# The last semaphore wait of an operation, carried by the operation instead of by an instruction of its own

## The diff under test

Operations that are a single instruction on VectorE, ScalarE or GpSimd are marked `single`. For those the emitter takes the last of the waits that it would have placed and attaches it to the compute instruction; the waits ahead of it stay separate instructions. Matmul groups, transposes and DMA issues keep all their waits separate. The order of the operations and what they compute are untouched.

```diff
-    def add(self, eng, fn, reads=(), writes=(), tag="", cost=0.3):
+    def add(self, eng, fn, reads=(), writes=(), tag="", cost=0.3, single=False):
         op = Op(eng, fn, tag)
         op.cost = cost
+        op.single = single
...
                 for op in per[e]:
+                    pend = []
                     for d in op.deps:
                         s, v = done(d)
                         if waited.get(id(s), 0) >= v:
                             continue
                         waited[id(s)] = v
+                        pend.append((s, v))
+                    fused = None
+                    if op.single and not op.is_dma and pend:
+                        fused = pend.pop()
+                    for (s, v) in pend:
                         engine.wait_ge(s, v)
...
                         ins = op.fn(engine)
+                        if fused is not None:
+                            ins._wait_ge(fused[0], fused[1])
                         if op.needed:
                             ins.then_inc(esem[e], 1)
...
         def tt(eng, out, in0, in1, op, R, W):
-            return P.add(eng, lambda e: e.tensor_tensor(out=out, in0=in0, in1=in1, op=op), R, W, cost=ecost(eng, fsz(out)))
+            return P.add(eng, lambda e: e.tensor_tensor(out=out, in0=in0, in1=in1, op=op), R, W, cost=ecost(eng, fsz(out)), single=True)
... (the same for ts, stt, act, cp, memset, red and recip)
```

More of the change, by code:

```diff
@@ L30 @@
 class Op:
-    __slots__ = ("eng", "fn", "deps", "is_dma", "res", "dval", "needed", "mval", "tag", "cost", "idx", "sched", "fin", "crit", "start", "name", "is_bar")
+    __slots__ = ("eng", "fn", "deps", "is_dma", "res", "dval", "needed", "mval", "tag", "cost", "idx", "sched", "fin", "crit", "start", "name", "is_bar", "single")
     def __init__(self, eng, fn, tag=""):
@@ L36, in __init__ @@
         self.cost = 0.3
+        self.single = False
         self.is_bar = False
@@ L352, in ts @@
             if op1 is None:
-                return P.add(eng, lambda e: e.tensor_scalar(out=out, in0=in0, scalar1=s1, scalar2=None, op0=op0), R, W, cost=c)
-            return P.add(eng, lambda e: e.tensor_scalar(out=out, in0=in0, scalar1=s1, scalar2=s2, op0=op0, op1=op1), R, W, cost=c)
+                return P.add(eng, lambda e: e.tensor_scalar(out=out, in0=in0, scalar1=s1, scalar2=None, op0=op0), R, W, cost=c, single=True)
+            return P.add(eng, lambda e: e.tensor_scalar(out=out, in0=in0, scalar1=s1, scalar2=s2, op0=op0, op1=op1), R, W, cost=c, single=True)
         def stt(eng, out, in0, scalar, in1, op0, op1, R, W):
             return P.add(eng, lambda e: e.scalar_tensor_tensor(out=out, in0=in0, scalar=scalar, in1=in1, op0=op0, op1=op1), R, W,
-                         cost=ecost(eng, fsz(out)))
+                         cost=ecost(eng, fsz(out)), single=True)
         def act(out, in_, func, R, W, bias=0.0, scale=1.0, accum=None):
@@ L362, in act @@
             if accum is None:
-                return P.add("act", lambda e: e.activation(out=out, in_=in_, func=func, bias=bias, scale=scale), R, W, cost=c)
-            return P.add("act", lambda e: e.activation(out=out, in_=in_, func=func, bias=bias, scale=scale, accum_out=accum), R, W, cost=c)
+                return P.add("act", lambda e: e.activation(out=out, in_=in_, func=func, bias=bias, scale=scale), R, W, cost=c, single=True)
+            return P.add("act", lambda e: e.activation(out=out, in_=in_, func=func, bias=bias, scale=scale, accum_out=accum), R, W, cost=c, single=True)
         def cp(eng, out, in_, R, W):
@@ L368, in cp @@
             if eng == "act":
-                return P.add("act", lambda e: e.activation(out=out, in_=in_, func=AF.Copy), R, W, cost=c)
-            return P.add(eng, lambda e: e.tensor_copy(out=out, in_=in_), R, W, cost=c)
+                return P.add("act", lambda e: e.activation(out=out, in_=in_, func=AF.Copy), R, W, cost=c, single=True)
+            return P.add(eng, lambda e: e.tensor_copy(out=out, in_=in_), R, W, cost=c, single=True)
         def memset(eng, out, val, W):
-            return P.add(eng, lambda e: e.memset(out, val), [], W, cost=ecost(eng, fsz(out)) * 0.6)
+            return P.add(eng, lambda e: e.memset(out, val), [], W, cost=ecost(eng, fsz(out)) * 0.6, single=True)
         def red(eng, out, in_, op, R, W):
-            return P.add(eng, lambda e: e.tensor_reduce(out=out, in_=in_, axis=AX.X, op=op), R, W, cost=ecost(eng, fsz(in_)))
+            return P.add(eng, lambda e: e.tensor_reduce(out=out, in_=in_, axis=AX.X, op=op), R, W, cost=ecost(eng, fsz(in_)), single=True)
         def recip(out, in_, R, W):
-            return P.add("dve", lambda e: e.reciprocal(out=out, in_=in_), R, W, cost=ecost("dve", fsz(out), 6.0))
+            return P.add("dve", lambda e: e.reciprocal(out=out, in_=in_), R, W, cost=ecost("dve", fsz(out), 6.0), single=True)
         def mmcost(o, l):
```

## The program it belongs to

```python
def _prompt_layer(x, mem, ...):                       # x (4, 2048, 2048), w_in (2048, 7168)
    qa, ka, va, ga, qb, fb, ib, gb, qm, gm = _split_cols(x @ w_in)
    qa, ka, va = _rope(_heads(qa), pos), _rope(_heads(ka), pos), _heads(va)
    branches = [_dilated_prompt(qa, ka, va, w, d) for w, d in zip(WINDOWS, DILATIONS)]
    o_attn = _combine_dilations([br[0] for br in branches], [br[1] for br in branches])
    qh, kh, vh, logf = _hgrn_inputs(qb, fb, ib, lb)
    o_hgrn, s_fin = _hgrn_chunked(qh, kh, vh, logf, s0)
    o_mem = _mem_attend(_heads(qm), mk, mv)           # mk, mv = split(mem @ w_mem_kv)
    y = _merge(x, o_attn, ga, o_hgrn, gb, o_mem, gm, norm_g, w_out, ln_g, ln_b)
...
def _merge(...):
    z = concat([o_attn * silu(ga), rmsnorm(o_hgrn) * norm_g * silu(gb), o_mem * silu(gm)])
    r = DEEPNORM_ALPHA * x + z @ w_out
    return (r - mean(r)) * rsqrt(var(r) + LN_EPS) * ln_g + ln_b
# _sample_layer does the same for one new token of each sample, against its caches
```

## The kernel as it stood

| | |
|---|---|
| measured, median of 2 | 1716.09 us (1715.1 to 1717.07) |
| profiled execution, its own time | 1721.61 us |
| span of its slowest core (core 5) | 1720.1 us |
| spans of all cores | 1688.3 to 1720.1 us |
| TensorE matmul busy | 1201.6 us, 70% |
| VectorE / ScalarE / GpSimd busy | 781.0 (45%) / 602.4 (35%) / 610.7 us (36%) |
| VectorE / ScalarE / GpSimd instructions | 2158 / 2296 / 1274 |
| granted TensorE clock, core 5 | 0.821 |

### One profiled run, no edit

How to read it: one execution, slowest core, us unless ns; L and a number is a source line. 1 busy time by engine, 2 the same in 40 slices (tenths; PEclk the granted TensorE clock), 3 DMA queues, 4 the chain that set the end, 5 groups by cost and what they waited for, 6 DMA issues and landing times.

```text
span 1720.1 us, 30114 instructions; the slowest of 8 cores (1688.3 to 1720.1 us)
## 1 busy us (share of the span) xinstructions
PE 1201.6 (70%) x6858; PEld 676.5 (39%) x6858; DVE 781.0 (45%) x2158; ACT 602.4 (35%) x2296; POOL 610.7 (36%) x1274
## 2 busy tenths in 40 slices
PE   0489859586788712345989889899935767478883
PEld 0355434243444301223555656556522323233331
DVE  0133424343444422444454545546443474437885
ACT  0245536354554521111444444445521334310000
POOL 2125332323232313433353443534423342103334
PEclk9999979788897855556989898989957869599886
DMA  9957181816322217754550513500356580563321
GB/s 130 117 84 93 43 114 37 111 42 87 68 64 50 62 33 146 153 124 80 72 58 2 58 16 43 50 9 8 52 131 136 86 173 1 128 117 123 123 98 50
DMA packets 244679, 136.34 MB, mean 79 GB/s; under 512 B 164380, under 2 KB 232820, under 8 KB 241168
## 3 DMA queue, kind: packets, MB, share of 16 engines
q0 software_dynamic: 122336, 51.40, 25.9%
q1 hardware_dynamic: 122168, 83.02, 18.1%
HBM read 155.26 MB, written 30.53 MB: 108 GB/s over the span
## 4 chain that ended last, share of the span: by engine, by line
PE 46%; DMA 19%; issue 10%; SPq 8%; DVE 7%; POOL 5%; ACT 3%; POOLq 1%; DVEq 0%; ACTq 0%
PE psA L393 40%; SPq L415 8%; DMA rec_scr<-arena 5%; DMA z<-x_all 4%; DMA xT<-w_out 3%; POOL arena L348 2%; PE psA L401 2%; PE psB L409 2%; DMA arena<-smp_scr 2%; DVE arena L357 2%; DVE arena L376 2%; DMA arena<-rec_scr 2%; DVE arena L348 2%; PE psA L878 1%; ACT arena L369 1%
## 5 line engine op out<-in xcount | busy, mean ns | idle before, releaser
L393 PE MATMUL psA<-wbuf,xT 128*128 128x512 bf16 (+1 forms) x3328 | 652.2, 356 | 40.9 <-DMA wbuf<-w_in 17.6
L393 PEld LDWEIGHTS psA<-wbuf,xT 128*128 128x128 bf16 x3328 | 344.6, 106 | 294.1 <-issue 88.6
L348 POOL TENSOR_TENSOR arena<-arena 128x128 f32<-128x128 f32 (+6 forms) x262 | 237.4, 911 | 365.7 <-DVE arena L353 94.5
L348 DVE TENSOR_TENSOR arena<-arena 128x128 f32<-128x128 f32 (+9 forms) x535 | 208.4, 397 | 196.2 <-POOL arena L348 34.1
L363 ACT ACTIVATE arena<-arena 128x128 f32<-128x128 f32 (+5 forms) x733 | 188.4, 283 | 279.5 <-DVE arena L376 149.3
L393 PE MATMUL psA<-arena 128*128 128x128 bf16 (+1 forms) x768 | 155.3, 279 | 169.8 <-DVE arena L370 79.7
L376 DVE TENSOR_REDUCE arena<-arena 128x1 f32<-128x256 f32 (+4 forms) x236 | 133.2, 576 | 215.8 <-DMA rec_scr<-arena 171.7
L409 PE MATMUL psB<-identb,arena 128*128 128x128 bf16 x664 | 99.7, 243 | 122.2 <-ACT arena L364 58.8
L393 PEld LDWEIGHTS psA<-arena 128*128 128x128 bf16 x768 | 70.1, 107 | 238.4 <-issue 221.1
L348 POOL TENSOR_TENSOR arena<-stage,arena 128x64 f32<-128x64 f32 (+3 forms) x296 | 119.2, 418 | 95.9 <-DVE arena L348 65.1
L364 ACT ACTIVATE arena<-arena 128x256 bf16<-128x256 f32 x144 | 72.4, 503 | 218.8 <-POOL arena L373 218.0
(11 more groups left out here) (78 smaller groups left out, 1338.4 us busy)
## 6 DMA issues: line engine op xcount, KB each, us to landing
wbuf<-w_in POOLq DMA_DIRECT2D x48, 512.0 KB, 17.5
arena<-rec_scr SPq DMA_DIRECT2D x8, 1170.0 KB, 10.1
z<-x_all POOLq DMA_DIRECT2D x16, 512.0 KB, 18.4
xT<-w_out POOLq DMA_DIRECT2D x4, 2048.0 KB, 41.0
arena<-x_all SPq DMA_DIRECT2D x8, 1024.0 KB, 5.7
y<-arena SPq DMA_DIRECT2D x8, 1024.0 KB, 3.9
rec_scr<-arena SPq DMA_DIRECT2D x96, 65.0 KB, 1.7
arena<-v_scr SPq DMA_DIRECT2D x192, 32.0 KB, 1.9
```

Of the source, the lines that this page charges most:

```text
L348: return P.add(eng, lambda e: e.tensor_tensor(out=out, in0=in0, in1=in1, op=op), R, W, cost=ecost(eng, fsz(out)))
L393: ins = e.matmul(o, lhsT=l, rhs=r, start=(i == 0), stop=(i == n - 1))
```

## Measured

Faster: a run takes 1.6% less time than it did.

| | before | after |
|---|---|---|
| measured, first comparison | 1716.09 us | ratio 0.9842, 95% interval 0.9812 to 0.9871 |
| the same in us | 1716.09 | 0.9842 x 1716.09 = 1689.0 (1683.8 to 1694.0) |
| profiled execution, its own time | 1721.61 us | 1687.88 us |
| spans of the eight cores, mean | 1704.8 us | 1674.1 us |
| granted TensorE clock, median of each die | 0.833, 0.829 | 0.834, 0.837 |

The kernel is 1.6% faster, clear of the noise. In a second comparison the same pair gave 0.9868 (0.9824 to 0.9912). In some executions the cores of one die run at a lower clock and take some per cent longer; all ratios leave these out.

What follows compares the result with a forecast made beforehand. No single engine bounds the kernel: TensorE has 46% of the chain, VectorE, GpSimd and ScalarE 15%. 450 hand-overs at 0.04 us gave 18 us, adjusted to 16 us: 1716 - 16 = 1700 us, range 1680 to 1716.

Steps and rivals of the forecast that it cites:

- The saving per hand-over: Transpose on TensorE to ScalarE's copy, a 0.08 us gap: a carried wait saves 0.02 to 0.06 us, taken as 0.04.
- The number of hand-overs: VectorE, GpSimd and ScalarE pieces of the chain: 258 us less 100 us, divided by 0.35 us, about 450 hand-overs.
- met waits run in the shadow: Waits already met when the engine reaches them run during the operation before, so removing them gives nothing.
- The queue in front of TensorE: Where matmuls fill the stream, the gain only shortens TensorE's queue, costing a few of the 18 us.
- The opposite outcome: Carried waits hold the engine's start-up: each of 450 hand-overs loses 0.02 us, time 1725 us; no separate chance given.

## Review

### Why the prediction was right, and which of its terms were off

The prediction said 1700 us, with a range from 1680 to 1716, and a gain from shorter hand-overs between the small operations. The measured ratio of 0.9842 is 1689 us. The mechanism holds; that the sum came so near is in part luck, since its two factors were off in opposite directions.

**The main cause.** In the kernel before, an operation with an unmet semaphore had a separate wait instruction in front of it. When the semaphore came, the engine's sequencer (the part that takes up its instructions one after the other) first worked through that instruction, and through every other wait that stood behind it, and only then did the operation start. Where the operation carries the wait that ends its idle time, that step is gone. For 165 pairs of dependent VectorE operations the gap fell from 104 to 34 ns, and for 173 pairs on ScalarE from 92 to 32 ns. The proof goes in both directions: with one more wait behind the last, already met, the VectorE gap grew to 173 ns and the time by 1.67% (interval 0.98 to 2.37%); with all 5,002 removed instructions put back in the engines' idle time, the gap stayed at 34 ns and the ratio was 0.9876, beside 0.9868 for the changed kernel in the same comparison.

A part of the gain may have come by way of TensorE's clock, which the prediction left out. The matmuls' busy time fell by 7 us in the mean of the cores. As the mean of the runs the granted clock was 0.834 with the change, and also with the 5,002 waits put back in idle time, beside 0.830 for the kernel before; with the last wait placed twice it was 0.820, beside 0.828. It moved with the length of the hand-overs, and no run separates the two.

**The saving per hand-over was the mis-sized term.** The prediction took 0.04 us, from a range of 0.02 to 0.06, since it counted the wait's own 0.02 us and one of the small gaps around it. The runs show 0.070 us on VectorE (104 - 34 ns) and 0.060 on ScalarE (92 - 32). At the very hand-over that was read, transpose to ScalarE's copy, 0.08 us became 0.02 to 0.03. Most of the short gap in front of the operation belonged to the wait, not half of it.

**The number of hand-overs was too high.** The prediction put 450 on the path: it took 100 us of the 258 us off for long pieces and divided the other 158 us by 0.35 us. Along the chain that ended last in the kernel before (core 5), the pieces of 1 us and more are 101 us, as estimated, and the others are 617 with a mean of 0.25 us, so the small operations were more than 450. But not every one of them had an unmet wait of its own: the separate waits of the three engines on the chain fell from 740 to 376 on core 5 and from 754 to 393 on core 6, by 364 and 361 (worked out from the traces). With 360 hand-overs at about 0.065 us the sum is 23 us, near the 27 us measured; with 450 at 0.04 it was 18. The two errors pulled in opposite directions, and the size of the step weighed more. The count is an estimate, as the chain took another route: on core 6 TensorE's part of it fell from 753 to 695 us and VectorE's rose from 131 to 165 us.

**Most of the waits that stayed on the chain stand in one place.** It is the first of four barriers in the kernel, where GpSimd's memset has 265 separate waits in front of it, for 23 semaphores, up to 30 values of each one after the other. The change takes one of 266 away. On all eight cores the last DMA lands with 221 of them still to come, all met by then, and the memset starts 14.1 us later (core 6):

```profile
619.87 1.92 DMA rec_scr<-arena
...
621.81 0.02 POOLq L257
...
635.87 0.10 POOL barscr L447
```

Before the change it is the same with 228 waits and 14.2 us. The emitter places no wait for a value when a higher one of the same semaphore has been waited for, so with the highest values first in the list most of these would not be there. By an estimate from these rows that is worth up to 14 us, half of what the whole change gave; it wasn't run.

**That met waits run in the shadow is only half true.** It holds while the operation ahead is running or the engine is idle, as the 5,002 extra waits show. It fails for a met wait that stands behind the one that ends the idle time: 69 ns on VectorE. An operation with two waits still has one separate after the change. In 37 pairs on VectorE that is the very wait that ends the idle time, because the emitter lists it first, and the gap fell from 173 to 104 ns only; in 23 pairs where it is listed last and so is carried, the gap fell from 104 to 34 ns.

**The queue in front of TensorE** was to cost a few of the 18 us. That step has support: the stage in which TensorE is busy for 89% of the time gained 0.8%, against 4.2% and 3.3% in the two stages where it is busy for 36% and 61%. How many us were lost there was not measured by itself.

**The opposite outcome**, a carried wait that holds the engine's start-up and adds 0.02 us each time, is not what happens: on VectorE and ScalarE an operation with a carried wait starts 32 to 34 ns after the end of the one that it waited for.

The Trainium skill, Perfetto Trace Analysis, section "DVE / Act Engine Instruction (TENSOR_ADD, Activation, etc)", says that such an instruction goes into a wait queue together with its semaphore wait once it is decoded, and starts from there when the semaphore is satisfied. The short gap of 34 ns agrees with an operation that is decoded before its semaphore comes. The section also has the sequencer free for the next instruction from then on. In the trace no separate wait was recorded as executed before the operation ahead of it had started, in any of the 629 cases on VectorE of core 6 after the change; the records here don't show such running ahead.

The Trainium skill, VectorE: DVE Perf Modes, section "The DRAIN you can't avoid", says of eight chained VectorE copies that the semaphore costs nothing extra. Here it differs: with no wait the next operation starts 81 ns before the end of the one ahead, with a carried wait 34 ns after it, with a separate one 104 ns after it. The measurement decides.

### What to carry to other kernels

Count the separate waits along the chain that ended last, not in the program: each of them at a hand-over cost 60 to 70 ns here, the others, in idle time, nothing that could be measured. Put the wait that is met last on the operation itself, and waits that are met earlier ahead of it, not behind it. The emitter here goes by the order of its list instead, and 37 VectorE pairs kept a gap of 104 ns for it. Look at barriers first: here 221 met waits in a row took 14.1 us, and the change left them. Expect little in stages where one engine is full.

### What the runs showed of the hardware that was not expected

- A semaphore wait has a record of 21 ns on VectorE and 17 ns on ScalarE and GpSimd, but takes 69, 55 and 61 ns of sequencer time, the distance of two waits in a row. The records understate it three times over.
- A met wait behind the one that ends the idle time costs as much as that one (173 - 104 = 69 ns on VectorE, beside 104 - 34 = 70 ns).
- A met wait ahead of it costs nothing, as long as the operation before is still running: 104 ns with it and 104 ns without it in the kernel before.
- The 69 ns may also be why extra waits can't be thrown in anywhere: put in front of every carried wait, without regard to the room there, they gave 0.9906 where the changed kernel had 0.9842 and 0.9868 in its two comparisons. The intervals overlap, and neither comparison ran beside it, so how much of that is real stays open.
